# Dense stages that open on the unscaled residual, with the token scale on their outputs

### What does this kernel compute?

```python
def rmsnorm(x, g):
    return x * lax.rsqrt(jnp.mean(x * x, axis=-1, keepdims=True) + EPS) * g

for i in range(2):
    hn = rmsnorm(x, mix_norm[i])
    q, k, v, g_ret, glu_val, glu_gate, gates = split(hn @ w_in[i])
    r = retention(rotary(q), rotary(k), v)            # normed, gated by silu(g_ret)
    u = glu_val * sigmoid(glu_gate)
    u = silu(layernorm(causal_conv_31_taps(u)))
    x = x + (g_a * (r @ w_ret_o) + g_b * (u @ w_conv_o + b)) @ w_out[i]
    hn = rmsnorm(x, ffn_norm[i])
    x = x + (silu(hn @ w1) * (hn @ w3)) @ w2          # i = 0, width 2816
    # i = 1: top 2 of 8 experts
return rmsnorm(x, final_norm)
```

### What was edited?

The first stage of each mixer and the dense FFN no longer wait for the norm. They multiply x times the gain, split into `oh` and `ol` chunk by chunk as x is made; the scale of each token is worked out meanwhile and applied to the outputs (for the mixer in the first 4 of the 8 GLU pairs, after which the stage goes over to `hnh` and `hnl` made as before; for the FFN in all 22 chunks). `w_out` and `w2` go column by column, so that one chunk of x at a time is finished (`add_column`); `w2` runs after all of `w1` and `w3`. At the start the constants, two chunks of x and the first weight unit are loaded first. The taps of the convolution are dealt out otherwise.

```diff
-GLU_TAPS = (0, 3, 6, 6, 6, 6, 6, 6)
-QK_TAPS = 2
+GLU_TAPS = (0, 0, 0, 3, 5, 6, 6, 6)
+QK_TAPS = (2, 3, 2, 3, 2, 3, 2, 3)
...
-TAIL = [("co", 0), ("co", 1), ("co", 2)] + [u for c in range(N_CO - 3) for u in (("wo", c), ("co", c + 3))] + \
-    [("wo", 5), ("wo", 6), ("wo", 7)]
+TAIL = [("co", c) for c in range(N_CO)] + [("wo", c) for c in range(N_WO)]
...
+OPEN_PAIRS = 4
...
 @block.sync
+            sp.dma_start(con[:, 0:C_LATER], consts[:, 0:C_LATER]).then_inc(con_in, 16)
+            load_x(0)
+            load(0, 0)
+            for c in range(1, 4):
+                load_x(c)
+            for s in range(1, RING):
+                load(s, s)
...
 @block.scalar
+            def open_hi(n, c):
+                wait_x(act, n, c)
+                nc.scalar.activation(oh[:, c, :], x[:, c, :], ACT.Identity, scale=gain_of(n, c)).then_inc(oh_done, 1)
...
+            def start():
+                act.wait_ge(con_in, 16)
+                open_hi(0, 0)
+                open_hi(0, 1)
+                split_hi(0)
+                for c in range(2, KC):
+                    open_hi(0, c)
+                split_hi(1)
+                for c in range(KC):
+                    square(0, c)
+                load_root_table()
+                split_hi(2)
+                split_hi(3)
...
+                root_of(2 * l)
                 for p in range(8):
                     split_hi(U + GLU0 + 2 * p + 4)
+                    if p == 0:
+                        spread_out(2 * l)
...
+                    if p < OPEN_PAIRS:
+                        act.wait_ge(ab_done, OPEN_PAIRS * l + p + 1)
+                        gate = gab[:, p % 2, T:2 * T]
...
                     split_hi(U + GLU0 + 2 * p + 5)
+                    if p < 2:
+                        for c in range(4 * p, 4 * p + 4):
+                            norm_hi(c)
...
 @block.vector
+            def open_lo(n, c):
+                dve.wait_ge(oh_done, 8 * n + c + 1)
+                nc.vector.scalar_tensor_tensor(out=ol[:, c, :], in0=x[:, c, :], scalar=gain_of(n, c),
+                                               in1=oh[:, c, :].bitcast(F32), op0=ALU.mult,
+                                               op1=ALU.subtract).then_inc(ol_done, 1)
+
+            def add_column(n, c, units):
+                dve.wait_ge(unit_done, units)
+                nc.vector.tensor_tensor(x[:, c, :], pb[c % 4][:, 0:T], x[:, c, :], ALU.add).then_inc(x_done, 1)
...
+                inverse(2 * l)
                 for p in range(8):
                     split_lo(U + GLU0 + 2 * p + 4)
+                    if p < OPEN_PAIRS:
+                        if p == 0:
+                            dve.wait_ge(invb_done, 2 * l + 1)
+                        dve.wait_ge(unit_done, U + GLU0 + 2 * p + 2)
+                        nc.vector.tensor_tensor(gab[:, p % 2, :]..., pa[p % 4][:, :]..., invb[:, :]...,
+                                                ALU.mult).then_inc(ab_done, 1)
...
+                    if p < 2:
+                        for c in range(4 * p, 4 * p + 4):
+                            norm32(c)
...
                     split_lo(U + GLU0 + 2 * p + 5)
+                    if p in (1, 2):
+                        norm_lo(2 * p - 2)
+                        norm_lo(2 * p - 1)
...
 @block.tensor
+            def two(u, dst, ah, al, made):
+                (first_bank, _), (second_bank, _) = dst
+                out = [bank[:, o:o + T] for bank, o in dst]
+                def chunk(j, i):
+                    made(i)
+                    w = whi[:, (u + j) % RING, i * P:(i + 1) * P]
+                    mm(out[j], w, ah[:, i, :], start=i == 0 and (j == 0 or second_bank is not first_bank), ...)
+                    mm(out[j], w, al[:, i, :], start=False, stop=False, skip_group_check=True)
+                for j in range(2):
+                    pe.wait_ge(hi_done, u + j + 1)
+                    for i in range(KC - 1):
+                        chunk(j, i)
+                for j in range(2):
+                    chunk(j, KC - 1)
+                for j in range(2):
+                    pe.wait_ge(lo_done, u + j + 1)
+                    for i in range(KC):
+                        ins = mm(out[j], wlo[:, (u + j) % RING, i * P:(i + 1) * P], ah[:, i, :], ...)
+                    ins.then_inc(unit_done, 1)
...
-                opening(U + GLU0, 2 * l, half)
-                for j in range(4, N_GLU):
+                n = 2 * l
+                if l == 0:
+                    pe.wait_ge(warm_zero, 1)
+                    keep_warm(WARM_START, pa[1])
+                    project(U, half(0), oh, ol, made=opened(n))
+                    project(U + 1, half(1), oh, ol)
+                else:
+                    two(U, ((pa[0], 0), (pa[0], T)), oh, ol, opened(n))
+                stat(n, pb[0])
+                for j in range(2, N_GLU):
+                    if j == 3:
+                        scales(n, pb[1])
+                    if j < 2 * OPEN_PAIRS:
+                        project(U + GLU0 + j, half(j), oh, ol)
+                        continue
+                    if j == 2 * OPEN_PAIRS:
+                        pe.wait_ge(nh_done, 8 * l + 8)
+                        pe.wait_ge(nl_done, 4 * l + 4)
...
                     project(U + GLU0 + j, half(j), hnh, hnl)
```

More of the change, by code:

```diff
@@ L304, in _, with load, load_x @@
         def _(sp):
-            for c in range(4):
+            def load(u, slot):
+                sp.dma_start(raw[:, slot, :], wts[u]).then_inc(landed[slot], 16)
+            def load_x(c):
                 sp.dma_start(x[:, 2 * c:2 * c + 2, :], xt[:, 2 * c:2 * c + 2, :]).then_inc(x_in[c], 16)
             sp.dma_start(con[:, 0:C_LATER], consts[:, 0:C_LATER]).then_inc(con_in, 16)
-            def load(u, slot):
-                sp.dma_start(raw[:, slot, :], wts[u]).then_inc(landed[slot], 16)
-            for s in range(RING):
+            load_x(0)
[3 more added lines that the diff above has]
+            for s in range(1, RING):
                 load(s, s)
@@ L375, in load_root_table, with square, root_of @@
                 nc.scalar.activation(small[:, 0:1], eps, ACT.Sqrt)
-            def norm(n):
+            def open_hi(n, c):
+                wait_x(act, n, c)
+                nc.scalar.activation(oh[:, c, :], x[:, c, :], ACT.Identity, scale=gain_of(n, c)).then_inc(oh_done, 1)
+            def square(n, c):
+                wait_x(act, n, c)
+                nc.scalar.activation(xsq[:, c, :], x[:, c, :], ACT.Square).then_inc(sq_done, 1)
+            def root_of(n):
+                act.wait_ge(stat_done, n + 1)
+                nc.scalar.activation(small[:, 2:2 + TT], pb[0][:, 0:TT] if n < 3 else pa[0][:, 0:TT], ACT.Sqrt,
+                                     bias=eps).then_inc(rms_done, 1)
@@ new lines, in spread_out @@
+            def spread_out(n):
+                act.wait_ge(bc_done, n + 1)
+                nc.scalar.copy(invb[:, :], pb[1][:, 0:T]).then_inc(invb_done, 1)
+            def start():
[11 more added lines that the diff above has]
+                split_hi(3)
@@ L388, in norm @@
[L388 to L403, removed]
+                                         ACT.Square).then_inc(sq_done, 2)
@@ L497, in mixer @@
                         split_hi(U + TAIL0 + n + 4)
+                    if what == "wo":
+                        if l == 0:
+                            open_hi(1, c)
+                        square(2 * l + 1, c)
+                    if n == len(TAIL) - 1:
+                        split_hi(U + TAIL0 + n + 4)
                     if what == "co":
@@ L503, in ffn @@
                 U, F = MIXER_UNITS, DENSE_CHUNKS
-                def chunk(f, i=None):
-                    split_hi(U + 3 * f + 3 + (f == 0), i)
-                    act.wait_ge(unit_done, at(U + 3 * f + 1 + (f == 0), i, FFN_UNITS))
-                    if f >= 2:
[L509 to L527, removed]
+                root_of(1)
+                for f in range(F):
+                    split_hi(U + 2 * f + 4)
+                    if f == 0:
+                        spread_out(1)
+                    act.wait_ge(fab_done, f + 1)
+                    if f >= 2:
+                        act.wait_ge(f32_done, f - 1)
+                    nc.scalar.activation(fs[:, f % 2, :], fab[:, f % 2, 0:T], ACT.Silu).then_inc(fs_done, 1)
+                    split_hi(U + 2 * f + 5)
+                    act.wait_ge(f32_done, f + 1)
+                    nc.scalar.copy(fhh[:, f, :], f32_[:, f % 2, :]).then_inc(fh_done, 1)
+                load_root_table()
+                for d in range(F):
+                    if d < F - 1:
+                        split_hi(DOWN0 + d + 4)
+                    for c in range(KC):
+                        if down_ends(c) == d:
+                            open_hi(2, c)
+                            square(2, c)
+                    if d == F - 1:
+                        split_hi(DOWN0 + d + 4)
             def split_block(i, j):
@@ L589, in moe, with split_lo @@
```

(227 more changed lines are left out.)

150 lines of the change are left out of this document (78 added, 72 removed).

### What does the profiler show before the change?

One profiled execution on the slowest core, in us unless ns is written; L12 is line 12 of the kernel. 1 busy time (PEld: TensorE's weight loads), 2 busy tenths in 40 slices (PEclk: granted clock), 3 DMA queues, 4 the chain that ended last, 5 costly groups with the idle time before them and its releaser, 6 DMA issues.

```text
span 1388.9 us, 25265 instructions
## 1 busy us (share of the span) xinstructions
PE 1358.8 (98%) x9782; PEld 1313.8 (95%) x9782; DVE 1100.4 (79%) x1465; ACT 743.3 (54%) x801; POOL 3.4 (0%) x10
## 2 busy tenths in 40 slices
PE   8999999999999999999999999999999999999997
PEld 8998999999999999999899999999999999999996
DVE  5999989776655555598999977668888889889886
ACT  5534435564444444543444556436666666667664
POOL 0000000000000000000000000000000000000000
PEclk9999999999999999899999999989999999999998
DMA  6656545546465655366654555555988988988870
GB/s 252 193 180 190 166 138 152 179 151 188 128 204 181 181 182 183 121 194 185 185 164 137 153 175 160 166 228 214 347 308 326 347 316 312 343 311 334 332 272 30
DMA packets 57096, 295.53 MB, mean 213 GB/s; under 512 B 6336, under 2 KB 6464, under 8 KB 44608
## 3 DMA queue, kind: packets, MB, share of 16 engines
q1 hardware_dynamic: 57024, 294.51, 63.0%
HBM read 293.44 MB, written 1.05 MB: 212 GB/s over the span
## 4 chain that ended last, share of the span: by engine, by line
PE 96%; DVE 2%; ACT 1%; DMA 0%; issue 0%; SPq 0%; DVEq 0%; ACTq 0%
PE pa L1035 14%; PE pa L1039 14%; PE pa L1036 14%; PE pa L1342 9%; PE pa L1156 6%; PE pa L1321 6%; PE pa L1322 6%; PE pa L1325 6%; PE pb L1036 2%; PE pb L1035 2%; PE pb L1039 2%; PE pa L1053 2%; PE pb L1297 1%; PE pb L1296 1%; PE pb L1179 1%; PE pa L1061 1%
## 5 line engine op out<-in xcount | busy, mean ns | idle before, releaser
L371 ACT CAST whi<-raw 128x1024 fp32r<-128x1024 f32 x290 | 303.2, 1047 | 325.6 <-PE pa L1039 227.7
L611 DVE TENSOR_TENSOR wlo<-raw,whi 128x1024 fp32r<-128x1024 f32 x290 | 353.8, 1221 | 136.1 <-ACT whi L371 132.8
L854 DVE TENSOR_TENSOR blo<-braw,bhi 128x3072 fp32r<-128x3072 f32 (+1 forms) x98 | 302.6, 3094 | 44.2 <-ACT bhi L534 43.9
L1035 PE MATMUL pa<-hnh,whi 128*128 128x256 f32 x1280 | 315.6, 284 | 0.0
L1036 PE MATMUL pa<-hnl,whi 128*128 128x256 f32 x1280 | 314.0, 283 | 0.0
L534 ACT CAST bhi<-braw 128x3072 fp32r<-128x3072 f32 (+1 forms) x98 | 251.2, 2564 | 33.2 <-PE pa L1325 33.2
L1036 PEld LDWEIGHTS pa<-hnl,whi 128*128 128x128 f32 x1280 | 245.7, 192 | 0.0
L1035 PEld LDWEIGHTS pa<-hnh,whi 128*128 128x128 f32 x1280 | 245.6, 192 | 0.0
L623 DVE SCALAR_TENSOR_TENSOR cv<-up,con,cv 128x256 f32<-128x256 f32 x480 | 199.9, 478 | 8.7 <-ACT cv L414 8.7
L1039 PE MATMUL pa<-hnh,wlo 128*128 128x256 f32 x1280 | 179.7, 283 | 0.0
L1321 PE MATMUL pa<-bhi,xgh 128*128 128x384 f32 (+1 forms) x512 | 163.6, 329 | 2.2 <-DVE xgl L953 2.2
(11 more groups left out here) (224 smaller groups left out, 1990.6 us busy)
## 6 DMA issues: line engine op xcount, KB each, us to landing
raw<-wts SPq DMA_DIRECT2D x290, 512.0 KB, 3.7
braw<-big SPq DMA_DIRECT2D x72, 1536.0 KB, 7.8
braw<-last_group SPq DMA_DIRECT2D x24, 1024.0 KB, 5.5
con<-consts SPq DMA_DIRECT2D x1, 1752.0 KB, 11.7
x<-xt SPq DMA_DIRECT2D x4, 256.0 KB, 4.2
out<-yout SPq DMA_DIRECT2D x4, 256.0 KB, 2.2
con<-consts SPq DMA_DIRECT2D x1, 137.5 KB, 5.0
```

The source lines that it names most:

```text
L371: nc.scalar.copy(whi[:, u % RING, :], raw[:, u % RING, :]).then_inc(hi_done, 1)
L611: nc.vector.tensor_tensor(wlo[:, u % RING, :], raw[:, u % RING, :], whi[:, u % RING, :].bitcast(F32), ALU.subtract).then_inc(lo_done, 1)
L854: nc.vector.tensor_tensor(blo[:, j % BSPLIT, 0:w], braw[:, j % BRAW, 0:w], bhi[:, j % BSPLIT, 0:w].bitcast(F32), ALU.subtract).then_inc(lo ...
L1035: mm(dst(i), w, xh(i), start=first(i), stop=False, skip_group_check=True)
```

### What were the times without the change?

| what | before |
|---|---|
| time, median of 3 runs | 1392.3 us (1392.29 to 1392.39) |
| span of the profiled execution | 1388.9 us |
| TensorE busy | 1358.8 us, 98% |
| VectorE busy | 1100.4 us, 79% |
| ScalarE busy | 743.3 us, 54% |
| chain that ended last | PE 96%, DVE 2%, ACT 1% |
| mean of one `wlo` of a unit, DVE | 1221 ns |
| mean of one `whi` of a unit, ACT | 1047 ns |
| granted clock, 382 to 450 us | 1.00 |
| granted clock, 369 to 382 us and 567 to 582 us | 0.90 and 0.80 |

### Did it help?

Change in run time: +0.86%.

The changed kernel takes 1403.62 us (median of four runs, 1403.19 to 1404.98) against 1392.3 us before: ratio 1.0086, 95% interval 1.0073 to 1.0099. It is 0.9% slower. The profiled execution spans 1401.4 us against 1388.9 us.

A forecast was written before the change was run, and what follows sets the result against it. It took TensorE, busy for 98% of the span, as the bound. From 1392.3 us, 20 us gained at the start and two borders and 4 us taken back gave 1376.3 us; predicted 1376 us, 8 in 10 between 1369 and 1384.

The forecast's parts named there:

- TensorE bounds the kernel: Whole kernel: TensorE sets the time, busy for 98% of the span, with 2.88 us per unit in full stretches.
- The FFN's two phases: Dense FFN: the two phases keep the same matmuls and leave both elementwise engines room; no cost in the sum.
- The switch to the normed copy: Each mixer, at the ninth GLU unit: TensorE stalls 1 to 4 us; 4 us taken back for both layers.
- The taps moved later: Layer norm in each mixer: TensorE stalls a few tenths of a us more.
- The borders: Two dense stage borders: 19.8 and 22.1 us each become about 13.7 us, gaining 6.1 and 8.4 us.
- The start, 5.5 us: Kernel start: the first four units end near 24 us instead of 29.56 us, 5.5 us gained.
- The third norm, nothing: Third norm: no gain, since TensorE's own warm matmuls fill it.
- The way to the other side: GLU and QK stages: VectorE falls behind for good, TensorE waits 29 us for wlo, ending near 1401 us; slower 0.03.

### Why was the prediction wrong?

It forecast 1376 us with 0.94 for faster; the time is 1403.6 us. The main cause of the slowdown is the order of the work in the two in-order queues of ScalarE and VectorE in the FFN: a circle of eight handovers takes 6.23 us for each chunk of two units that TensorE would do in 5.76 us, and TensorE then stops for 4.4 us before w2. Moving one rounding ahead of silu in ScalarE's queue, with no work added or removed, took the kernel from 1403.6 to 1389.2 us (ratio to the kernel before 0.9979 instead of 1.0086) and the last 62 units of the FFN from 192.3 to 178.5 us.

Step by step:

- **TensorE bounds the kernel.** True before the change, not after it in the FFN. In the FFN of the changed kernel VectorE is busy 61% of the time and ScalarE 44% (12.2 and 8.7 us of each 20 us between 400 and 500 us), and they set the pace together.
- **The FFN's two phases (first all of w1 and w3, then w2) "leave both elementwise engines room", so the FFN was put at no cost. This is the step that failed.** It looked at how full each engine would be, not at the path through both. Before, a chunk had three units, 8.64 us of TensorE, and a circle of 6.23 us would have stayed hidden. The change takes the w2 unit out of the chunk, which leaves 5.76 us, and puts a scaling of 0.68 us into the circle. The price was 13.5 us: 8.0 us from 17 chunks at 6.23 instead of 5.76 us, the rest from the stop ahead of w2 and the lower clock behind it. The sum had nothing for it.
- **The switch to the normed copy, 1 to 4 us in each mixer, 4 us in the sum for both.** The mechanism was right: TensorE waited 2.7 and 3.5 us ahead of the ninth GLU unit. The term was too small: it took 4 us where its own range allowed up to 8, and it left out the clock: behind each wait the matmuls went at half pace. With both, it cost 4.2 and 6.3 us. The reason given, 15 us or more of VectorE work in about 14 us, holds for the order in which the kernel has it: between the scale's arrival and the last low part VectorE does 15.3 us of work by the lengths in the trace (three scalings, three products, five wlo, the copy and its low parts). But not all of it has to come first. Making the last low parts one GLU pair earlier, all work kept, removed both waits and brought the time to 1394.8 us.
- **The taps moved later, "a few tenths".** Between the V stage and the end of w_out the kernel lost 1.5 us in the first layer and 2.9 us in the second. TensorE's wait for the layer norm's sums grew from 1.4 to 2.0 us in each layer, its wait ahead of ret_o from 0.8 to 1.7 us, and 1.4 us more went to a clock drop in the second layer. With five taps moved forward on top of the two reorderings the wait for the sums was 1.4 us again, and the kernel took 1377.8 us against 1381.8, 2.5 us of it seen in the trace. The longer wait ahead of ret_o stayed; VectorE's queue has four taps among the operations in front of it that it didn't have before, but no run moved these away, so that cause is not shown.
- **The borders.** The new length was right: 13.7 us forecast, 13.74 us measured, twice, at a full clock. (Its terms, 11.5 us for four units and 1.9 us for the sums and the scale, add up to 13.4; those matmuls took 1.68 and 0.45 us.) The old length was read wrong: the chain leaves TensorE in the middle of the last unit, 1.3 us before that unit ends. So the gains were 4.8 and 7.1 us and not 6.1 and 8.4.
- **The start, 5.5 us.** 4.4 us in the trace: the four units end at 25.16 us and not near 24. With the same opening code they ended between 24.98 and 25.34 us in three other traces, and at 27.67 us in one in which the first matmuls went at half pace. Why not near 24 was not tested.
- **The third norm, nothing.** Right in size: 0.4 us. That the warm matmuls are the reason was not tested.
- **The way to the other side** was VectorE falling behind for good in GLU and QK, with TensorE waiting for wlo in each unit and a time near 1401 us. No such wait is in the trace. That 1401 us lies near the measured time is luck: the lasting loss was in the FFN, and it was one of latency and not of capacity.

The gains at the start and at the two borders were real: 4.4 + 4.8 + 7.1 us in the trace. With both orders put right the kernel runs at 1381.8 us, 0.75% faster than before (ratio 0.9925, interval 0.9898 to 0.9952), and with the five taps as well at 1377.8 us.

### What carries over to other kernels?

When a change takes a piece of TensorE's work out of a loop step, add up the longest closed path of handovers through the other engines' in-order queues and compare it with what is left of the step; busy shares say nothing about it. An operation whose inputs are ready belongs ahead of one that waits, and one with a deadline belongs ahead of one that is buffered. Look for a chain of work in which the bounding engine no longer appears. And when reading how long a border lasts, take the last matmul from TensorE's own timeline, as the chain may leave it earlier.

### What did the runs show that was not expected?

**A short wait cost up to 1.8 times its length.** After the 3.49 us wait in the second layer the chain of work shows TensorE's steps at 0.21 us and the low part of a unit at 1.71 us, where 0.12 and 0.96 us are usual:

```profile
596.02 3.49 issue
599.51 0.55 PE pa L1139
600.06 0.21 PE pa L1140
...
603.26 1.71 PE pa L1143 x8
607.14 0.96 PE pa L1143 x8
```

The granted clock was 0.65 on the mean from 596 to 605 us, and the steps fit its lower level, 1.2 GHz, after the wait and 2.4 GHz again from about 605.5 us on. The 3.49 us wait cost 6.3 us in all. The Trainium skill, "TensorE: Matmul & The Clock Gate", Part 1, gives these two levels for a cold and a warm array; the step lengths agree. The price is not fixed. The same wait of 3.49 us in the run with only the FFN order changed cost 5.0 us, as the short steps came back 3.1 us after it and not 6.1 us. The 1.68 us waits ahead of ret_o left the steps at 0.12 us. The 2.0 us wait for the layer norm's sums brought them to 0.21 us for some 3 us in the second layer of the changed kernel, for a similar stretch in both layers of the run with only the low parts moved, and in neither layer of the run with only the FFN order changed, though it was 2.0 us in all of them; what decides it is open.

**TensorE looks busy while it loses time.** In the FFN of the changed kernel, in the windows view (busy time of each engine with the count of instructions, then clock, DMA share, GB/s), first for the changed kernel and then for the kernel before:

```profile
460.00:480.00 20.00, 19.84 (x157) 18.90 (x156) 12.68 (x17) 8.16 (x13) 0.00 (x0) 1.00 0.53 168
```
```profile
382.00:557.00 175.00, 175.00 (x1461) 175.00 (x1460) 91.96 (x104) 77.25 (x105) 0.00 (x0) 1.00 0.60 187
```

TensorE is 99% busy with 157 matmuls in 20 us, where before the change it did 1461 in 175 us, 167 in 20 us. The count shows a loss of 6%; the matmuls' busy time does not, and neither does the list of waits. The weight loads' busy time, the second engine in these rows, does: 18.90 of 20 us, 94.5%, where before it was 100%. The Trainium skill, "Perfetto Trace Analysis", Identifying the Most-Contended Engine, says that the matmul busy share is a poor measure of how near TensorE is to its peak; these rows agree.
